# Gain and bias of the last layer norm, moved from VectorE to GpSimd

**Trace summary.** How to read it: one execution, slowest core, us unless ns; L and a number is a source line. 1 busy time by engine, 2 the same in 40 slices (tenths; PEclk the granted TensorE clock), 3 DMA queues, 4 the chain that set the end, 5 groups by cost and what they waited for, 6 DMA issues and landing times.

```text
span 1833.1 us, 21531 instructions
## 1 busy us (share of the span) xinstructions
PE 1484.2 (81%) x8202; PEld 935.3 (51%) x8202; DVE 1153.1 (63%) x1175; ACT 805.8 (44%) x866; POOL 424.5 (23%) x327
## 2 busy tenths in 40 slices
PE   3899999949999999977899409899989998899920
PEld 2565555529999999852345304444444444444410
DVE  6346465555555555524398727877787777877738
ACT  7265533323333333325200306656665666566511
POOL 4400111122222222100465160212122222212120
PEclk9999899969999999987899659999998999999965
DMA  7621211100000000021211357999898898989564
GB/s 209 218 81 38 58 35 36 34 1 1 1 0 0 0 0 0 0 97 49 85 58 46 161 161 278 362 360 377 340 362 358 361 360 341 374 358 369 229 224 170
DMA packets 74639, 302.08 MB, mean 165 GB/s; under 512 B 18128, under 2 KB 40672, under 8 KB 62288
## 3 DMA queue, kind: packets, MB, share of 16 engines
q1 hardware_dynamic: 56976, 239.03, 34.9%
q0 software_dynamic: 17600, 62.20, 8.8%
HBM read 261.33 MB, written 39.88 MB: 164 GB/s over the span
## 4 chain that ended last, share of the span: by engine, by line
PE 45%; DVE 24%; ACT 13%; issue 10%; POOL 4%; DMA 2%; DVEq 0%; POOLq 0%; ACTq 0%; SPq 0%
PE ps L1614 12%; DVE big L1149 7%; PE ps L1583 7%; PE ps L1781 6%; ACT big L1455 6%; PE ps L1806 4%; PE ps L1807 4%; PE ps L1809 4%; PE ps L1620 3%; DVE big L911 3%; PE ps L1603 2%; POOL scr_tok L680 1%; DVE big L1172 1%; DVE big L1164 1%; ACT big L1374 1%
## 5 line engine op out<-in xcount | busy, mean ns | idle before, releaser
L1149 DVE TENSOR_TENSOR big<-big 128x4096 bf16<-128x4096 f32 x96 | 424.0, 4419 | 136.2 <-ACT big L1455 136.2
L1455 ACT ACTIVATE big<-big 128x4096 bf16<-128x4096 f32 x96 | 347.1, 3620 | 222.8 <-PE ps L1809 217.1
L1806 PE MATMUL ps<-big 128*128 128x512 bf16 x768 | 307.2, 400 | 64.1 <-DVE big L1164 61.7
L1807 PE MATMUL ps<-big 128*128 128x512 bf16 x768 | 308.7, 402 | 0.0
L1614 PE MATMUL ps<-big 128*128 128x128 f32 x2176 | 272.0, 280 | 17.5 <-DVE big L911 5.7
L1614 PEld LDWEIGHTS ps<-big 128*128 128x128 f32 x2176 | 256.1, 192 | 30.6 <-DVE big L911 9.5
L1583 PE MATMUL ps<-big 128*128 128x347 f16 (+1 forms) x1656 | 257.2, 317 | 14.5 <-DVE big L778 11.2
L1583 PEld LDWEIGHTS ps<-big 128*128 128x128 f16 (+1 forms) x1656 | 163.9, 100 | 110.8 <-issue 16.2
L1809 PE MATMUL ps<-big 128*128 128x512 bf16 x768 | 201.3, 399 | 0.0
L1367 ACT ACTIVATE big<-ps 128x512 f32<-128x512 f32 (+2 forms) x119 | 62.9, 567 | 251.7 <-PE ps L1620 168.4
L1806 PEld LDWEIGHTS ps<-big 128*128 128x128 bf16 x768 | 77.8, 101 | 171.8 <-DVE big L1164 76.7
(11 more groups left out here) (269 smaller groups left out, 1623.5 us busy)
## 6 DMA issues: line engine op xcount, KB each, us to landing
big<-in_w_exp_gate_dram SPq DMA_DIRECT2D x32, 2048.0 KB, 10.3
big<-in_w_exp_up_dram SPq DMA_DIRECT2D x32, 2048.0 KB, 9.3
big<-in_w_exp_down_dram SPq DMA_DIRECT2D x32, 2048.0 KB, 8.5
scr_y<-big POOLq DMA_DIRECT2D x32, 512.0 KB, 8.3
big<-in_w_in_dram SPq DMA_DIRECT2D x22, 512.0 KB, 4.1
scr_h<-big POOLq DMA_DIRECT2D x16, 512.0 KB, 3.4
scr_y<-big POOLq DMA_DIRECT2D x1, 8192.0 KB, 26.1
big<-scr_h SPq DMA_DIRECT2D x16, 512.0 KB, 5.1
```

The costliest lines, as they stand in the source:

```text
L1149: v.tensor_tensor(wsp[s][k][1], raw[k], wsp[s][k][0], ALU.subtract).then_inc(s_lo[k], 1)
L1455: f(wsp[s][k][0], raw[k], ACT.Copy).then_inc(s_hi[k], 1)
L1806: mm(out_, x[0][:, k, :], w[0][:, k, cs], start=k == 0, stop=False)
L1807: mm(out_, x[0][:, k, :], w[1][:, k, cs], start=False, stop=False)
```

**Timings so far.**

| what | value |
|---|---|
| time, median of 3 runs | 1835.12 us (1831.9 to 1835.37) |
| the profiled execution's own time | 1835.12 us |
| its span in the trace, first to last instruction | 1833.1 us |
| POOL's last indirect DMA (L728) starts | 1798.40 us |
| last operation of VectorE (L1231) starts | 1828.65 us |
| wait of the store queue for the last stores | 2.3 us |
| VectorE busy, 1779 to 1801 us | 21.16 of 22.00 us |
| VectorE busy, 1801 to 1834 us | 27.82 of 33.00 us |
| POOL busy, 1779 to 1801 us | 5.66 of 22.00 us |
| POOL busy, 1801 to 1834 us | 0.00 of 33.00 us |

**Computes.**

```python
def layer_norm(x, g, b):
    xf = x.astype(F32)
    mu = jnp.mean(xf, -1, keepdims=True)
    var = jnp.mean(jnp.square(xf - mu), -1, keepdims=True)
    return ((xf - mu) * lax.rsqrt(var + LN_EPS) * g.astype(F32) + b.astype(F32)).astype(x.dtype)

    # in hierarchical_moe: each token's two expert rows, weighted by its two gates
    y = (ybuf[dest].astype(F32) * gate_s[:, None]).astype(h.dtype)
    out = jnp.zeros((M, D), h.dtype).at[tok_s].add(y)

    # in reference:
        ffn = hierarchical_moe(h, ...)
        h = layer_norm(DEEPNORM_ALPHA * h + ffn, ln2_g[l], ln2_b[l])
```

**Patch.** VectorE now makes the normalised tile in one TENSOR_SCALAR, with the mean and the reciprocal of the standard deviation as its two scalars (xhat), after the reciprocal instead of around it. GpSimd multiplies that tile by the gain and adds the bias, two TENSOR_TENSOR in place on o_x, and the store waits for it. GpSimd does this after it has issued the gather of the tile four ahead. The wait for the gain and bias rows (s_ln2) goes over to GpSimd, and SyncE's load of further residual rows waits for xhat.

```diff
-        O_D = Steps(sem("s_od"), ["y2", "res", "st0", "st1", "agg", "gain", "rstd", "out"])
+        O_D = Steps(sem("s_od"), ["y2", "res", "st0", "st1", "agg", "rstd", "xhat"])
         O_A = sem("s_oa")
+        O_P = Steps(sem("s_op"), ["gain", "bias"])
...
+        def finish(pl, g, ti):
+            b = ti % 2
+            pl.wait_ge(O_D.sem, O_D.at(ti, "xhat"))
+            g.tensor_tensor(o_x[b], o_x[b], lng, ALU.mult).then_inc(O_P.sem, 1)
+            pl.wait_ge(O_P.sem, O_P.at(ti, "gain"))
+            g.tensor_tensor(o_x[b], o_x[b], lnb, ALU.add).then_inc(O_P.sem, 1)
...
             for ti in range(NT):
-                sp.wait_ge(O_D.sem, O_D.at(ti, "out"))
+                sp.wait_ge(O_P.sem, O_P.at(ti, "bias"))
                 sp.dma_start(out[0, ti * P:(ti + 1) * P, :], o_x[ti % 2]).then_inc(s_out[ti % 2], 16)
                 if ti + AHEAD < NT:
+                    sp.wait_ge(O_D.sem, O_D.at(ti, "xhat"))
                     rows_back(ti + AHEAD)
...
+            pl.wait_ge(s_ln2, 32)
             def fetch(ti):
...
                 if ti + AHEAD < NT:
                     pl.wait_ge(O_D.sem, O_D.at(ti, "res"))
                     fetch(ti + AHEAD)
+                finish(pl, g, ti)
...
-            dv.wait_ge(s_ln2, 32)
             for ti in range(NT):
...
-                own(O_D, ti, "agg", v.bn_aggr(out=mv, in_=st6.rearrange("p a b -> p (a b)")))
+                v.bn_aggr(out=mv, in_=st6.rearrange("p a b -> p (a b)")).then_inc(O_D.sem, 1)
+                dv.wait_ge(O_A, ti + 1)
+                own(O_D, ti, "rstd", v.reciprocal(rstd[:, 1:2], rstd[:, 0:1]))
                 if ti >= 2:
                     dv.wait_ge(s_out[b], 16 * (ti // 2))
-                own(O_D, ti, "gain", v.scalar_tensor_tensor(out=o_x[b], in0=hr[q], scalar=mv[:, 0:1], in1=lng,
-                                                            op0=ALU.subtract, op1=ALU.mult))
-                dv.wait_ge(O_A, ti + 1)
-                own(O_D, ti, "rstd", v.reciprocal(rstd[:, 1:2], rstd[:, 0:1]))
-                own(O_D, ti, "out", v.scalar_tensor_tensor(out=o_x[b], in0=o_x[b], scalar=rstd[:, 1:2], in1=lnb,
-                                                           op0=ALU.mult, op1=ALU.add))
+                own(O_D, ti, "xhat", v.tensor_scalar(o_x[b], hr[q], mv[:, 0:1], rstd[:, 1:2], ALU.subtract, ALU.mult))
```

**Forecast.** The prediction took VectorE to bound the last stage, taking turns with GpSimd after the change. Seven longer periods (about 7 us) plus 4.3 us after the last normalising pass made 11 us slower: 1846 us, range 1838 to 1852.

**Effect.** Run time went up by 0.89%.

The changed kernel takes 1850.45 us (median of 5 runs, 1844.47 to 1852.13) beside 1833.40 us of the kernel before (5 runs): a ratio of 1.0089, 95% interval 1.0063 to 1.0115, so 17 us slower, within 12 to 21. The profiled execution took 1852.13 us, its span is 1850.6 us.

What follows compares the result with a forecast made beforehand.

Steps and rivals of the forecast that it cites:

- main cause: Last stage: VectorE's weighted sum and residual, with two SBUF inputs, cannot run while GpSimd holds a TENSOR_TENSOR reading SBUF.
- the period per tile: Last stage: 0.81 + 1.28 + 1.23 + 2 x 2.35, a little over 8.1 us for 7.13; seven periods cost about 7 us.
- the end of the program: Behind the last tile: the store stays as it is, so nothing is added there.
- The normalising pass: Last stage: its 0.81 us counted among the passes taking turns with GpSimd, as it is short for its size.
- the cover: Last stage: VectorE's statistics run during GpSimd's work, so the 8.02 us sum per tile has no term for them.
- The last tile: After the last normalising pass GpSimd still has 4.75 us, where one 1.29 pass ended the work: 4.3 us more.
- The other side of the forecast: Last stage: weighted sum and residual do not wait for GpSimd, giving about 1831 us; chance 0.07 faster, 0.07 within 0.2%.

**Why the prediction was right, and what it mis-sized.**

The change cost 17 us (ratio 1.0089, interval 1.0063 to 1.0115) where 11 were forecast; direction and main cause were right. Two terms of the sum were not: the period per tile came out too short, and the end of the program was put at no change.

**Main cause: the two engines exclude each other.** The forecast was that VectorE's weighted sum and residual, which read two SBUF tensors, cannot run while GpSimd holds a TENSOR_TENSOR that reads SBUF. In the changed kernel they took 3.46 and 3.24 us in the last three tiles, for 1.28 and 1.23 before. With one of their two inputs moved to PSUM, and GpSimd doing the same passes, they took 1.29 and 1.22 throughout, the period of a late tile, from one normalising pass to the next, fell from 9.85 to 5.66 us, and the kernel took as long as the one before (ratio 1.0003, 0.9981 to 1.0026). The stage lasted 55.2 us from the first weighted sum to the last arithmetic, for 71.6 in the changed kernel and 57.9 before. So freeing these two operations gave back 16.4 us, more than the 13.6 us that the change cost in the stage. The Trainium skill, SBUF — State Buffer, "Who interferes with whom", states that a VectorE instruction with two SBUF inputs contends with a GpSimd instruction that reads SBUF, and also that a VectorE instruction with at most one SBUF input, outside what it calls the 2-port performance modes, does not contend with GpSimd. The runs agree with both halves: 3.46 and 3.24 us with two SBUF inputs, and with PSUM 1.29 and 1.22 beside GpSimd passes of 2.35.

**The normalising pass waits too.** The forecast counted it among the passes that take turns, with no more reason than that it is short for its size. It has one SBUF input and takes 0.81 alone, and 2.90 in the three tiles where a GpSimd pass began with it. Moving the other two operations to PSUM did not free it: it still reached 2.60 there. The statistics, also with one SBUF input, did not wait: two halves took 1.42 beside GpSimd's gain, as before the change. Why the one waits and the other does not, these runs leave open.

**The period per tile was mis-sized.** The forecast put one normalising pass, one weighted sum, one residual and two GpSimd passes, 8.1 us, into each tile and took the statistics as covered by GpSimd's work: seven periods, 7 us more than before. (The 7.13 us of a tile before, from which it counted, is right as the distance between starts of tiles; from 1822.84 to 1829.94 it is 7.10.) Measured, the first normalising pass started at 1777.43 and the last at 1837.91, 8.64 us a tile; 7 x (8.64 - 7.13) adds 10.6 us. What failed is the cover. In the last three tiles both GpSimd passes ran ahead of the residual, one before and one after the weighted sum, and then GpSimd stood idle for 4.24 us while VectorE made the statistics: 9.85 us, everything in a row. Three such periods make 8.2 of the 10.6 us. In three earlier tiles GpSimd's gather kept its passes off long enough: the weighted sum and residual did not wait, only the normalising pass did, and GpSimd's two gathers and two passes filled the period, 7.7 us. The tile ahead of these also took 7.7, with the weighted sum run ahead of GpSimd's gain and only the residual waiting. No tile took the forecast's 8.1 us; that the mean comes near it is partly luck. With GpSimd put off until the next residual, the late tiles fell to 7.61, so it is the order that sets their 9.85. A first normalising pass 1.3 us earlier than the pass it is compared with (1777.43 for 1778.76) takes a little back.

**The last tile was sized rightly.** The forecast was 4.3 us more, since GpSimd's two passes now follow the last normalising pass: 1843.54 - 1837.91 = 5.63 us, for 1.29 before, is 4.34. The three terms give 10.6 - 1.3 + 4.3 = 13.6 us, the measured growth of the stage.

**The end was missed.** The forecast left what follows the last store as it was. But GpSimd's closing drain, an instruction behind the last of the program, ends 6.8 us after its last operation. Before, it ended at 1807.2, hidden; after the change GpSimd's last pass ends at 1843.54, and the end waits until 1850.4, although the last store is through 4 us sooner. That is 3.9 us. In the kernel before, with one GpSimd addition of 0.19 us put behind VectorE's last operation, the span ended 7.25 us after that operation and not 3.16.

**The other side of the forecast.** If the weighted sum and residual did not wait, the prediction had about 1831 us, 4 less than the 1835.12 from which it counted. The run with PSUM shows that case: the stage gets 2.8 us shorter than before (55.2 for 57.9), but the end behind the last arithmetic grows from 3.2 to 7.0, so nothing is gained. Its 1831.96 us stands beside 1830.86 of the kernel before, so that it comes near 1831 is luck.

**What to carry to other kernels.**

Before work goes from VectorE to GpSimd, look at what VectorE does meanwhile: here operations with two SBUF inputs, and the one-input normalising pass, each waited for nearly a whole GpSimd pass (2.0 to 2.2 us of 2.34), inside their durations and not as idle time, so compare means with an unhindered instance. If VectorE's second operand can lie in PSUM, that wait goes away (3.46 to 1.29 and 3.24 to 1.22 us here). And let GpSimd finish early: its last operation held the program's end for 6.8 us, whether it was 128x1024 or 128x1.

**What the runs showed of the hardware beyond that.**

GpSimd's closing drain ended 6.8 us after its last operation in all four kernels where that came last, behind passes of 2.33 us and behind one of 0.19 us alike.

The normalising pass is not the only one-input operation that takes longer beside GpSimd. In the ln1 stage of the kernel before, a copy of 128x4 took 2.19 us beside GpSimd's TENSOR_TENSOR that ran from 1004.89 to 1007.24, and 0.17 with GpSimd idle:

```profile
1005.08 2.19 DVE L1041 COPY big<-big 128x4 f32<-128x4 f32 x1
...
1034.08 0.17 DVE L1041 COPY big<-big 128x4 f32<-128x4 f32 x1
```

Which engine goes first is not read off the recorded starts when these lie 0.05 us apart or less: beside GpSimd's first gain in the changed kernel the weighted sum (1778.28) ran at once and the gain (1778.33) took 3.43 us, while in the last tiles the weighted sum (1828.90) waited for a gain recorded 0.05 us after it. Short of such ties, in the last stage of these runs the one that was under way finished first.
